# Hybrid stage: five parts of the later modulations multiplied and summed by GpSimd alone, ended at five fixed places

## What was changed

The side work is regrouped. Five parts, in the new order dense 0, dense 1, hybrid 2, dense 2, ssm 0, are computed by GpSimd alone: per chunk it issues a load, multiplies 128x1024 by a broadcast column, and adds into a sum (two instructions in place of VectorE's one). Two sums are used in turn, `macc` and the first half of `xn`. VectorE and TensorE have only the end of each part: TensorE's sum over partitions and VectorE's addition of the bias. These ends stand at five fixed places: at unit 16 of the input projection, at rows 2, 7 and 11 of the woven attention, and before the fourth of the eight tiles of the output projection. The other five parts go on as before, beside the dense stage. Two small additions (`nb`) and one clearing of `hid` move from GpSimd to VectorE. The old `side.step()` calls of the input projection and the attention are removed (not shown).

```diff
+        self.wait = 0
...
     def step(self):
         self.calls += 1
-        if self.calls % self.pace[1] < self.pace[0]:
+        if self.calls > self.wait and self.calls % self.pace[1] < self.pace[0]:
             self.next()
+
+    def begin(self, after):
+
+        self.calls, self.wait = 0, after
 
...
-SIDE = (("hyb", 0, 2, (2,)), ("dense", 1, 2, (0, 1, 2)), ("ssm", 2, 2, (0, 1, 2)), ("moe", 0, 0, (0, 1, 2)))
+SIDE = ((True, 2, (("dense", 0), ("dense", 1), ("hyb", 2), ("dense", 2), ("ssm", 0))),
+        (False, 2, (("ssm", 1), ("ssm", 2))), (False, 0, (("moe", 0), ("moe", 1), ("moe", 2))))
...
+    maccs = [macc[:, :], xn[:, 0, :]]
+
     def jobs():
-        for name, slot, third, which in SIDE:
-            chunks = [(p, k) for p in which for k in range(KC)]
-            yield name, slot, [beside[:, 0, :], beside[:, 1, :], gates[third][:, :]], chunks
+        for alone, third, parts in SIDE:
+            chunks = [(name, part, k) for name, part in parts for k in range(KC)]
+            yield alone, [beside[:, 0, :], beside[:, 1, :], gates[third][:, :]], chunks
+
+    def read(name, part):
+
+        return side.t.at(("gate", name, 1) if part == 2 else ("mod", name, part))
...
+                x, sums = bufs[n % 3], maccs[n // KC % 2]
+                if alone:
+                    e.wait_ge(*beside_landed[n % 3].at((name, part, k)))
+                    e.wait_ge(*S.v.at("sc"))
+                    if k == 0:
+                        e.wait_ge(*held[n // KC % 2])
+                        e.wait_ge(*c.hyb.v.at(("HT", 7)))
+                        e.tensor_tensor(sums, x, sc[:, 0:1].to_broadcast([128, D]), ALU.mult).then_inc(*side.g.up((name, part, k)))
+                    else:
+                        e.tensor_tensor(x, x, sc[:, k:k + 1].to_broadcast([128, D]), ALU.mult).then_inc(*side.g.up())
+                        e.wait_ge(*side.g.now())
+                        e.tensor_tensor(sums, sums, x, ALU.add).then_inc(*side.g.up((name, part, k)))
+                free[n % 3] = (side.g if alone else side.v).at((name, part, k))
+                if k < KC - 1:
+                    continue
+                held[n // KC % 2] = read(name, part)
+                if part == 2:
+                    if name in ("ssm", "moe"):
...
+                    if name == "hyb":
+                        e.wait_ge(*S.t.at(("cols", later[-1])))
+                    if name == "dense":
+                        e.wait_ge(*S.t.at(("mod", "hyb", 0)))
+                    e.dma_start(gates[GATE_SLOT[name]][:, :], io[name + "_mod_b"][0, 2 * D:3 * D].partition_broadcast(128)).then_inc(*bias_landed[name].up("bias"))
+                if alone:
                     yield
...
+    def side_vector(e, me):
+        last = NOTHING
+        for alone, bufs, chunks in jobs():
...
+            for n, (name, part, k) in enumerate(chunks):
+                if not alone:
+                    yield
...
+                else:
+                    for i in range(2):
+                        ps = c.psum.of(("gate", name, i))
+                        g = gates[GATE_SLOT[name]][:, i * 512:(i + 1) * 512]
+                        e.wait_ge(*side.t.at(("gate", name, i)))
+                        e.wait_ge(*bias_landed[name].at("bias"))
+                        e.tensor_tensor(g, g, ps.t[:, :], ALU.add).then_inc(*side.v.up(("gate", name)))
+                        c.psum.leave(("gate", name, i), side.v)
+                    me.done.add((name, "rows"))
+                if alone:
+                    yield
...
+                sums, ready = (maccs[n // KC % 2], side.g) if alone else (macc[:, :], side.v)
...
-        c.follow(e, "hyb_in")
         S.g.mark("in_end")
-        S.wait_for(e, "in_end")
-        e.memset(hid[:, :, :, :, :].rearrange("p a b c d -> p (a b c d)"), 0.0).then_inc(*g.up("hid0"))
-        c.follow(e, "hyb_attention")
-        for hf in range(2):
-            e.wait_ge(*v.at(("nb0", hf)))
-            e.wait_ge(*v.at(("branch", 0, hf)))
-            e.tensor_tensor(nb[0][:, hf, :], nb[0][:, hf, :], nb[1][:, hf, :], ALU.add).then_inc(*g.up(("nb", hf)))
+        c.side_g.to(5)
...
-        e.wait_ge(*g.at("hid0"))
+        e.memset(hid[:, :, :, :, :].rearrange("p a b c d -> p (a b c d)"), 0.0).then_inc(*v.up())
+        e.wait_ge(*v.now())
...
+    def modulations(e, side):
+
+        for n in range(12):
+            if n in (2, 7, 11):
+                side.next()
+            yield
...
+    def both(e, hf):
+
+        e.wait_ge(*v.at(("nb0", hf)))
+        e.wait_ge(*v.at(("branch", 0, hf)))
+        e.tensor_tensor(nb[0][:, hf, :], nb[0][:, hf, :], nb[1][:, hf, :], ALU.add).then_inc(*v.up(("nb", hf)))
...
@@ -1751,14 +1792,17 @@
                 tile_tensor(e, n - AHEAD)
             if 4 <= n < 11:
                 c.vectors_tensor(e, n - 4, bs)
+            if n == 16:
+                c.side_t.next()
             gla_tensor(e, n)
         S.t.mark("in_end")
-        weave(branch_tensor(e, 0), branch_tensor(e, 1), blocks(e, 0, compressed_tensor, blocks_tensor), blocks(e, 1, None, blocks_tensor))
+        weave(branch_tensor(e, 0), branch_tensor(e, 1), blocks(e, 0, compressed_tensor, blocks_tensor), blocks(e, 1, None, blocks_tensor), modulations(e, c.side_t))
         c.side_banks = bs2
+        c.side_t.begin(3)
         project_quarters(c, e, S, O, mh, ml, 0, [[k] for k in range(8)], lambda k: v.at(("ml", k)), [[4, 5], [6, 7]],
                        lambda e: mix_tensor(e, range(4)), lambda e, n: mix_tensor(e, range(4, 8) if n == 2 else ()))
         c.side_banks = c.banks
-        c.side_t.until(("hyb", "rows"))
+        c.side_t.until(("ssm", ("cols", 0)))
         S.t.mark("end")
 
     def scalar(e):
@@ -1798,20 +1842,21 @@
                 U.split_lo(e, n)
             if 4 <= n < 11:
                 c.vectors_vector(e, n - 4)
+            if n == 16:
+                c.side_v.next()
             if n >= AHEAD:
                 tile_vector(e, n - AHEAD)
             gla_vector(e, n)
-        c.lead("hyb_in")
         S.v.mark("in_end")
         S.wait_for(e, "in_end")
-        weave(branch_vector(e, 0), branch_vector(e, 1), blocks(e, 0, compressed_vector, blocks_vector), blocks(e, 1, None, blocks_vector))
-        c.lead("hyb_attention")
+        weave(branch_vector(e, 0), branch_vector(e, 1), blocks(e, 0, compressed_vector, blocks_vector), blocks(e, 1, None, blocks_vector), modulations(e, c.side_v))
         v.mark("attention_end")
         for hf in range(2):
             o = mix[:, hf, 512:1024]
-            e.wait_ge(*g.at(("nb", hf)))
+            e.wait_ge(*v.at(("nb", hf)))
             e.wait_ge(*v.at(("branch", 1, hf)))
             e.tensor_tensor(o, o, nb[0][:, hf, :], ALU.add).then_inc(*v.up(("mix", hf)))
+        c.side_v.begin(3)
         for n in range(8 + AHEAD):
             if n < 8:
                 O.split_lo(e, n)
@@ -1821,7 +1866,7 @@
                 c.side_v.step()
                 if n == AHEAD + 2:
                     mix_vector(e, range(4, 8))
-        c.side_v.until(("hyb", "rows"))
+        c.side_v.until(("ssm", ("cols", 0)))
         c.lead("hyb_out")
         S.v.mark("end")
         c.dense.early_vector(e)
```

More of the change, by code:

```diff
@@ L933, in side_gpsimd @@
+    def read(name, part):
+        return side.t.at(("gate", name, 1) if part == 2 else ("mod", name, part))
     def side_gpsimd(e, me):
         free = [S.t.at(("cols", now[-1])), NOTHING, S.t.at(("mod", "hyb", 1))]
-        for name, slot, bufs, chunks in jobs():
-            w = io[name + "_mod_w"][0]
-            if name == "moe":
+        held = [NOTHING, NOTHING]
+        for alone, bufs, chunks in jobs():
+            if chunks[0][0] == "moe":
                 free[2] = c.hyb.v.at("gated")
@@ L941, in get @@
             def get(n):
-                part, k = chunks[n]
+                name, part, k = chunks[n]
                 e.wait_ge(*free[n % 3])
-                e.dma_start(bufs[n % 3], w[k * 128:(k + 1) * 128, part * D:(part + 1) * D]).then_inc(*beside_landed[n % 3].up((name, n)))
+                e.dma_start(bufs[n % 3], io[name + "_mod_w"][0][k * 128:(k + 1) * 128, part * D:(part + 1) * D]).then_inc(*beside_landed[n % 3].up((name, part, k)))
             get(0)
-            yield
+            if not alone:
+                yield
@@ L948, in side_gpsimd @@
             get(1)
-            yield
-            for n, (part, k) in enumerate(chunks):
+            if not alone:
+                yield
+            for n, (name, part, k) in enumerate(chunks):
                 if n + 2 < len(chunks):
                     get(n + 2)
[L953 to L956, removed]
-                        e.wait_ge(*free[2])
[L958 to L963, removed]
-                    yield
-                    yield
-                    me.done.add((name, "rows" if part == 2 else ("cols", part)))
@@ L987, in side_vector @@
                 yield
+    def side_vector(e, me):
+        last = NOTHING
+        for alone, bufs, chunks in jobs():
+            if not alone:
```

(58 more changed lines are left out.)

## The program it belongs to

```python
shift, scale, gate = split(silu(c) @ mod_w + mod_b, 3)     # mod_w is 1024 x 3072
mix = hybrid_mixer(rmsnorm(x) * norm * (1 + scale) + shift, ...)
x = x + gate * mix
```

## Baseline

| | before |
|---|---|
| median of 3 runs | 2633.59 us |
| lowest, highest | 2630.77, 2640.56 us |
| the profiled execution's own time | 2639.54 us |
| its span in the profile | 2637.7 us |
| busy over the span: TensorE (PE) | 2425.0 us, 92% |
| VectorE (DVE) | 1984.6 us, 75% |
| ScalarE (ACT) | 1431.5 us, 54% |
| GpSimd (POOL) | 210.9 us, 8% |
| VectorE busy on `macc`, 55 to 300 us | 49.22 us in 41 instructions |

### Profiler output for the unedited kernel

The page is one execution under the profiler, slowest core; times in us unless marked ns, Lnnn a source line. Parts: engine busy times, 40 slices in busy tenths (PEclk is TensorE's granted clock), DMA queues, the critical chain, the costliest instruction groups (busy, mean ns, idle before and its releaser), DMA issues.

```text
span 2637.7 us, 32879 instructions
## 1 busy us (share of the span) xinstructions
PE 2425.0 (92%) x13850; PEld 2105.0 (80%) x13850; DVE 1984.6 (75%) x2208; ACT 1431.5 (54%) x1594; POOL 210.9 (8%) x265
## 2 busy tenths in 40 slices
PE   4877899898899999999999999998997999897998
PEld 3756799687777888888888888887886997886997
DVE  6756777686657888989888889886666775767675
ACT  3312443464546777767676767675444653444562
POOL 1101001000000000000000000000311110221110
PEclk8986899897889999999999999999998999998999
DMA  9652678432246999999999999995224453323551
GB/s 317 214 201 88 213 273 297 161 133 92 96 171 231 348 361 347 360 349 359 352 354 345 360 342 365 340 368 186 96 76 151 162 211 136 115 78 118 197 185 76
DMA packets 263559, 608.44 MB, mean 231 GB/s; under 512 B 18472, under 2 KB 33083, under 8 KB 263403
## 3 DMA queue, kind: packets, MB, share of 16 engines
q1 hardware_dynamic: 247808, 554.39, 58.4%
q0 software_dynamic: 14640, 51.49, 5.7%
q10 hardware_dynamic: 954, 0.37, 0.1%
HBM read 605.17 MB, written 1.05 MB: 230 GB/s over the span
## 4 chain that ended last, share of the span: by engine, by line
PE 80%; DVE 10%; ACT 5%; DMA 2%; issue 1%; POOL 1%; SPq 0%; PEldq 0%; PEld 0%; DVEq 0%; ACTq 0%; POOLq 0%
PE ps L132 78%; PE ps L136 2%; DVE eb L153 1%; DMA slots<-in_hyb_mod_w 1%; DVE X L153 1%; ACT L142 1%; DVE ul_in L145 1%; DVE xn L153 1%; DVE macc L153 1%; ACT uh_ffn L139 0%; DMA beside<-in_dense_mod_w 0%; ACT eb L139 0%; ACT xn L139 0%; DVE ul_ssm_w L145 0%; DVE gate L153 0%
## 5 line engine op out<-in xcount | busy, mean ns | idle before, releaser
L145 DVE TENSOR_TENSOR ul_moe_w<-slots,uh_moe_w 128x2048 fp32r<-128x2048 f32 x334 | 762.6, 2290 | 108.4 <-ACT uh_moe_w L139 108.2
L139 ACT ACTIVATE uh_moe_w<-slots 128x2048 fp32r<-128x2048 f32 x334 | 640.1, 1918 | 215.7 <-PE ps L132 188.9
L132 PE MATMUL ps<-uh_moe_w,XGh 128*128 128x512 f32 x896 | 356.6, 398 | 3.1 <-DVE XGl L145 2.1
L132 PE MATMUL ps<-uh_moe_w,XGl 128*128 128x512 f32 x896 | 349.5, 390 | 0.0
L132 PE MATMUL ps<-ul_moe_w,XGh 128*128 128x512 f32 x896 | 348.9, 389 | 0.0
L145 DVE TENSOR_TENSOR ul_ffn<-slots,uh_ffn 128x2048 fp32r<-128x2048 f32 x62 | 142.1, 2292 | 100.7 <-ACT uh_ffn L139 100.7
L132 PE MATMUL ps<-HTf,uh_ffn 128*128 128x256 f32 x704 | 201.2, 286 | 2.8 <-DVE HTlf L145 2.8
L132 PE MATMUL ps<-HTf,ul_ffn 128*128 128x256 f32 x704 | 200.8, 285 | 0.0
L132 PE MATMUL ps<-HTlf,uh_ffn 128*128 128x256 f32 x704 | 200.8, 285 | 0.0
L132 PEld LDWEIGHTS ps<-uh_moe_w,XGh 128*128 128x128 f32 x896 | 168.3, 188 | 38.8 <-DVE XGl L145 2.3
L132 PEld LDWEIGHTS ps<-uh_moe_w,XGl 128*128 128x128 f32 x896 | 168.2, 188 | 35.8
(11 more groups left out here) (511 smaller groups left out, 5565.0 us busy)
## 6 DMA issues: line engine op xcount, KB each, us to landing
slots<-in_moe_w_gu SPq DMA_DIRECT2D x111, 2048.0 KB, 8.6
slots<-in_moe_w_down SPq DMA_DIRECT2D x56, 2048.0 KB, 8.1
slots<-in_w_up SPq DMA_DIRECT2D x20, 2048.0 KB, 7.9
slots<-in_w_in SPq DMA_DIRECT2D x14, 2048.0 KB, 8.5
slots<-in_dense_w_gu SPq DMA_DIRECT2D x10, 2048.0 KB, 10.1
slots<-in_ssm_w_in SPq DMA_DIRECT2D x10, 2048.0 KB, 8.1
slots<-in_w_down SPq DMA_DIRECT2D x10, 2048.0 KB, 8.4
slots<-in_dense_w_down SPq DMA_DIRECT2D x5, 2048.0 KB, 12.3
```

What stands on the lines that cost most here:

```text
L132: return self.e.matmul(o, lhsT, rhs, start=start, stop=stop, skip_group_check=skip) if self.e else DONE
L139: return self.e.activation(o, i, f, **kw) if self.e else DONE
L145: return self.e.tensor_tensor(o, a, b, op) if self.e else DONE
```

## Timing with the edit

Change in run time: +1.2%.

The changed kernel took 2671.24 us (median of 4 runs, 2667.97 to 2671.99), the kernel before 2634.34 us (4 runs, 2630.77 to 2640.56). The ratio is 1.012 with a 95% interval of 1.0098 to 1.0142, so it is slower by 32 us by the ratio and by 36.9 us by the medians. The prediction was 2645 us, 11 us slower, with a range up to 2670: the direction holds, the size is about three times what was forecast. The ratio puts the changed kernel at about 2665 us, near the upper end of the range; the median of its own runs is 1.2 us above that end. The profiled execution itself took 2670.78 us, its span is 2669.0 us.

A forecast was written before the change was run, and what follows sets the result against it. TensorE bounds the kernel, often waiting in the hybrid stage. Less 32 us of old waits, plus 20 us of new ones, it reaches the fourth output tile at about 265 us, then waits until about 290, 13 us later: 2645 us, range 2608 to 2670.

The forecast's parts named there:

- the lock between the two engines delays VectorE: Hybrid stage: where both engines read two SBUF operands one waits; some 40 VectorE instructions about 1.1 us each, 20 us on path.
- 32 us come off the path with the old transfers and the work on `macc`: Hybrid stage, 55 to 335 us: transfers 7.3% and VectorE's macc work 4.1% of the chain; most of 32 us goes.
- TensorE then waits for GpSimd's last sum, until about 290 us: Before the fourth output tile: TensorE arrives at about 265 us, waits until about 290, 13 us later than before.
- GpSimd needs 2.4 us for 1024 columns: GpSimd's side work: each 1024-column instruction about 2.4 us, a chunk about 5.3 us, five parts about 200 us.
- The way to the other side, 2612 us: Hybrid stage: cheaper broadcast multiplication or milder lock, all five ends find sums ready, most of 32 us stays gained: 2612 us.

## Looking back

### Why the prediction was right or wrong

**The cause.** The change made the kernel slower by 1.2% because VectorE's instructions that read two SBUF operands, and some that read one, wait for GpSimd instructions that read SBUF. In the hybrid stage (55 us to the dense stage's input) VectorE's instructions other than those on the old sum `macc` took 78.9 us more, and the stage ends 36.7 us later. With GpSimd's multiplications and additions cut to 8 of 1024 columns, and all the rest of the change in place, they took only 4.2 us more, the stage ended 48.1 us earlier than in the changed kernel and the kernel ran at 0.9957 of the time before. With GpSimd kept nearly as busy by clearings, which read nothing, it ran at 0.9929. With GpSimd's instructions cut in halves of 512 columns and otherwise the same work it ran at 1.0032.

**Step: the lock between the two engines delays VectorE.** The mechanism was right, its size was not. The prediction counted about 40 us of VectorE's work with two SBUF operands, some 40 waits of 1.1 us, and put 20 us of them on the path. Measured were about 76 us of waits in all (the 78.9 us less the work that was added or shifted), and some 43 to 48 us on the path: 48.1 us is the difference in the end of the stage between the changed kernel and the one with 8 columns, 43 us what their ratios differ by. Two things were left out. First, small instructions wait as long as large ones: `be`, with 8 columns, took 2.27 us in place of 0.17, so waits have to be counted by instructions and not by their work. And TENSOR_SCALAR, the scan and copies from SBUF to SBUF wait too. Second, such instructions follow each other in dependent rows (`hy`, `hy`, `hx`; `cs`, `cu`, `cf`; `Og`, `Og`, `mix`). There each wait is on the path, and after each short step the next finds a new GpSimd instruction running. The average wait was longer too: 1.47 us for `ul_hyb_in`, not 1.1.

**Step: 32 us come off the path with the old transfers and the work on `macc`.** This step was too large. The prediction took the share of the old loads and of VectorE's work on `macc` in the chain of waits (11.4% of 280 us) for what is gained when they go. They did go: but for one piece of 0.66 us no such entry is left in that stretch of the chain. But with GpSimd's arithmetic nearly removed the stage ended only 11.4 us earlier than before. TensorE was close behind that chain: from 110 to 157.7 us before, it was busy for 42.24 of 47.7 us, so in this stretch at most 5.5 us could be had, while the chain from 107.8 to 157.7 us had 12.9 us of transfers and 7.1 us of work on `macc`. In the run with 8 columns the chain from 98 to 139 us is TensorE's own work without a gap.

**Step: TensorE then waits for GpSimd's last sum, until about 290 us.** This wait did not occur. GpSimd ended at 282.06 us, near the 290 forecast, and that was luck: VectorE delayed GpSimd's 35 additions by about 12 us in all (94.6 us against 2.35 us each) and not by 40, the multiplications were cheaper by about 19 us, and the 24 us for which GpSimd stood idle until TensorE had read an older sum were in no term. But TensorE came to the place at 312.4 us, because VectorE had delayed it by much more than assumed, and had no idle time before it. In the forecast TensorE reached this place at about 265 us, 12 us earlier than before, and 25 us of waiting there made it 13 us late; measured, it reached the place 35 us late and waited for nothing. So the lock that the prediction named did decide the direction, but not by the wait that carried the sum. That 2645 us is no further off is in part luck: the 25 us that did not occur stood in for waits of VectorE and for a gain that was too large.

**Step: GpSimd needs 2.4 us for 1024 columns.** It holds for the addition (2.34 to 2.35 us undisturbed) and was too high for the multiplication by a broadcast column (1.89 to 1.93 us for most). This moved GpSimd's end.

**The way to the other side, 2612 us.** The prediction named a lock that is milder, or a cheaper multiplication, with all sums ready. A milder lock is about what the run with clearings shows (ratio 0.9929, or 2616 us of 2634). By the run with 8 columns the rest of the change gained some 11 us; the arithmetic on GpSimd cost 43 to 48.

**The clock.** The granted clock of TensorE over the stage was 0.81 before and 0.74 after, with TensorE waiting more often; in the run with 8 columns it was 0.81 again. Part of the 48.1 us is therefore matmuls at the lower level of 1.2 GHz in place of 2.4 GHz. How much was not measured by itself; TensorE's busy time in the stage, 199.54 us in the changed kernel and 191.51 us in the one with 8 columns, suggests at most about 8.0 us (an estimate from these two numbers).

**Outside the stage.** Of the 36.7 us some 5 were given back in the dense stage (212.3 us before, 207.7 after): there the chain before held 7.7 us of waiting for the bias of moe's gate, which is not on it after. The traces of the changed kernel and of its three variants are all 4.6 to 5.1 us shorter there, so this says nothing on the cause. Another 4.0 us were given back in the ssm stage (its products with the input weights: 212.3 us before, 208.3 after, 208.1 with halves, 201.3 with 8 columns, 201.5 with clearings). GpSimd's new work has ended before it; what the traces show to differ is the granted clock, from about 80 to 120 us after that stage's first matmul 0.75 before, 0.88 after and with halves, 1.00 in the other two. And the end of the program, from the first product with `ffn` weights of the further layers on, took 3.5 us more after (611.4 against 607.9 us), and 3.1 to 3.2 us more in the other three. So of the 55.8 us between the traced spans of the changed kernel and of the one with 8 columns, 7.0 us lie in the ssm stage, where the clock differed, and not in waits of VectorE for GpSimd.

### What to carry to other kernels

Work moved from VectorE to an idle GpSimd is not free for VectorE: what it costs is the number of VectorE instructions on the path with two SBUF operands (or TENSOR_SCALAR and copies within SBUF), times what is on average left of GpSimd's instruction. Here it was 76 us in all, of which 43 to 48 us were on the path. So put such work beside stretches in which VectorE reads PSUM, reduces, or has slack, and keep GpSimd's instructions short where it can't be; halving them won back between 46% and three quarters of the loss here, though two halves in a row sometimes held VectorE like one instruction. And read the share of an engine in the chain of waits as a bound only: look at how busy the next engine is in the same stretch before you count it as a gain.

### What the runs showed of the hardware

- An instruction of 8 columns on VectorE waited up to 2.1 us for GpSimd's 128x1024 multiplication or addition (`be` 0.17 to 2.27 us), while a reduction of 1024 columns (1220 ns), a reciprocal (3341 ns) and copies out of PSUM (684 to 687 ns) beside the same GpSimd work did not change.
- A scan with two SBUF operands (TENSOR_TENSOR_SCAN, 128x256) waits as well: 678 ns before, 2773 behind GpSimd's arithmetic, 678 with clearings only.
- VectorE's TENSOR_SCALAR of 8 columns (`cu`) took 172 ns before, 1663 behind GpSimd's arithmetic and 781 with clearings; TENSOR_TENSOR of 8 columns (`cf`) 169, 1854 and 170.
- Two GpSimd multiplications of 128x512 with no wait between them held `cu` for 1.76 us, to the end of the second.
- GpSimd's multiplication of 128x1024 by a broadcast column takes 1.89 to 1.93 us undisturbed, its addition of two full operands 2.35 us, its clearing of 128x1024 0.95 us.
